# A two-layer hybrid attention trunk on one core: modulation sums of two pieces kept in PSUM, four early column tiles instead of six

**Trace summary.** One profiled execution on the slowest core, in us unless ns is written; L12 is line 12 of the kernel. 1 busy time (PEld: TensorE's weight loads), 2 busy tenths in 40 slices (PEclk: granted clock), 3 DMA queues, 4 the chain that ended last, 5 costly groups with the idle time before them and its releaser, 6 DMA issues.

```text
span 2494.1 us, 36305 instructions
## 1 busy us (share of the span) xinstructions
PE 2335.1 (94%) x12736; PEld 1875.6 (75%) x12736; DVE 1435.8 (58%) x2460; ACT 576.9 (23%) x1114; POOL 1333.2 (53%) x1018
## 2 busy tenths in 40 slices
PE   0798999999999999999998999999999999999996
PEld 0566787877788877777886788787778888787885
DVE  8965654665677775675126155246677776335536
ACT  0211310222233333222024022022232232333001
POOL 6574447544444445555655644654544444554763
PEclk9998999998999999999999999999999999999998
DMA  9855336521122223454315533532222222221532
GB/s 351 307 210 193 121 135 230 172 102 61 67 69 68 72 73 110 155 202 156 100 63 195 197 99 103 184 121 94 69 69 71 73 69 68 69 82 62 193 135 93
DMA packets 94593, 315.92 MB, mean 127 GB/s; under 512 B 10918, under 2 KB 11174, under 8 KB 93382
## 3 DMA queue, kind: packets, MB, share of 16 engines
q1 hardware_dynamic: 86768, 295.46, 34.5%
q10 hardware_dynamic: 7644, 18.16, 2.1%
HBM read 303.86 MB, written 8.39 MB: 125 GB/s over the span
## 4 chain that ended last, share of the span: by engine, by line
PE 70%; DVE 15%; ACT 4%; POOLq 3%; issue 3%; DMA 2%; POOL 2%; DVEq 1%; ACTq 1%; SPq 0%
PE bank L653 14%; PE bank L655 14%; PE bank L654 13%; DVE arena L1715 9%; PE bank L1177 4%; PE bank L1176 4%; PE bank L1175 4%; DVE acc L1715 3%; ACT arena L1205 2%; PE bank L963 2%; PE bank L934 1%; PE bank L617 1%; POOLq L1657 1%; POOL w_lo L1655 1%; DVE tiny L1715 1%
## 5 line engine op out<-in xcount | busy, mean ns | idle before, releaser
L1655 POOL TENSOR_TENSOR w_lo<-ring,w_hi 128x512 fp32r<-128x512 f32 (+1 forms) x632 | 894.5, 1436 | 48.5 <-issue 1.3
L1651 POOL CAST w_hi<-ring 128x1024 fp32r<-128x1024 f32 (+1 forms) x320 | 356.4, 1114 | 1029.9 <-PE bank L655 844.6
L653 PE MATMUL bank<-h_hi,w_hi 128*128 128x512 f32 x1952 | 818.2, 419 | 9.3 <-POOLq L1657 9.3
L655 PE MATMUL bank<-h_hi,w_lo 128*128 128x512 f32 x1952 | 768.3, 394 | 0.0
L654 PE MATMUL bank<-h_lo,w_hi 128*128 128x512 f32 x1952 | 765.5, 392 | 0.0
L653 PEld LDWEIGHTS bank<-h_hi,w_hi 128*128 128x128 f32 x1952 | 370.9, 190 | 91.8 <-issue 15.0
L655 PEld LDWEIGHTS bank<-h_hi,w_lo 128*128 128x128 f32 x1952 | 368.8, 189 | 82.7
L654 PEld LDWEIGHTS bank<-h_lo,w_hi 128*128 128x128 f32 x1952 | 371.0, 190 | 72.5 <-issue 7.2
L1205 ACT ACTIVATE arena<-bank 128x512 f32<-128x512 f32 (+5 forms) x324 | 155.4, 480 | 660.0 <-PE bank L655 217.1
L1715 DVE SCALAR_TENSOR_TENSOR acc<-yT,cact,acc 128x1024 f32<-128x1024 f32 (+1 forms) x144 | 213.2, 1480 | 38.7 <-DMA acc<-in_b_mod 14.7
L1175 PE MATMUL bank<-w_hi,h_hi 128*128 128x512 f32 x448 | 175.7, 392 | 0.8 <-issue 0.8
(11 more groups left out here) (232 smaller groups left out, 2848.0 us busy)
## 6 DMA issues: line engine op xcount, KB each, us to landing
ring<-in_stream SPq DMA_DIRECT2D x352, 512.0 KB, 3.4
yT<-in_stream SPq DMA_DIRECT2D x128, 512.0 KB, 4.6
yT<-in_mod SPq DMA_DIRECT2D x32, 1024.0 KB, 7.8
arena<-in_x ACTq DMA_DIRECT2D x4, 1024.0 KB, 10.3
x_norm<-arena ACTq DMA_DIRECT2D x4, 1024.0 KB, 8.2
arena<-x_norm ACTq DMA_DIRECT2D x4, 1024.0 KB, 10.9
out<-arena SPq DMA_DIRECT2D x3, 1024.0 KB, 3.9
arena<-in_x SPq DMA_DIRECT2D x1, 2048.0 KB, 14.5
```

Of the source, the lines that this page charges most:

```text
L653: mm(PJ[b][:, :], hi, h_hi[:, k, :], start=(k == 0), stop=False)
L655: last = mm(PJ[b][:, :], lo, h_hi[:, k, :], start=False, stop=(k == KT - 1))
L1651: pool.tensor_copy(w_hi[:, par, 0:w], ring[:, slot, 0:w])
L1655: pool.tensor_tensor(w_lo[:, par, at], ring[:, slot, at], w_hi[:, par, at].bitcast(F32), ALU.subtract)
```

**Old kernel.**

| | us |
|---|---|
| median of 3 executions | 2489.19 |
| lowest and highest | 2485.69, 2492.6 |
| the profiled execution, whole | 2496.24 |
| its span, first to last instruction | 2494.1 |

**Task.**

```python
c_act = jax.nn.silu(c)
for l in range(DEPTH):                       # 2
    mod = c_act @ w_mod[l] + b_mod[l]        # w_mod[l]: 2048 x 6144
    shift, scale, gate = jnp.split(mod, 3, axis=-1)
    h = x * (1.0 + scale[:, None, :]) + shift[:, None, :]     # x: 1 x 512 x 2048
    p = h @ w_in[l]                          # columns of all heads, gates and keys
    (nq, nkc, nvc, nks, nvs, nkw, nvw, ng, nz, ...) = _split(p, IN_SPLITS)
    ...                                      # nsa, gated delta rule, stick breaking
    y = jnp.concatenate([y_nsa, y_gdn, y_sb], axis=-1) @ w_out[l]
    x = _layernorm(DEEPNORM_ALPHA * x + (1.0 + gate[:, None, :]) * y, ln_g[l], ln_b[l])
```

**Modification.** The running sums of pieces 1 and 2 no longer stay in SBUF: the first of the 16 additions of a part reads the SBUF sum and writes bank 5 or 6 (`MODS`), the next 14 read and write that bank, the last writes back to SBUF. Banks 5 and 6 were those of early tiles 4 and 5. `EARLY` becomes 4, and tiles 4 and 5 become ordinary column tiles of the first attention group, ahead of the gates' products (tile 4 and half of tile 5) and behind them. The tables are made to fit: narrow loads are j = 0, 1, 6, 9, there are 12 early loads in place of 16, and the lows of pieces 1 and 2 stand ahead of the splits of loads 8 and 11.

```diff
-SIDE_AHEAD = {12: 7, 13: 10, 14: 13, 15: 16, 16: 18, 17: 22}
+SIDE_AHEAD = {8: 7, 9: 10, 10: 12, 11: 12, 12: 12, 13: 13, 14: 14, 15: 16, 16: 18, 17: 22}
...
-EARLY = 6
+EARLY = 4
...
-SMALL_LOADS = (0, 1, 8, 12)
+SMALL_LOADS = (0, 1, 6, 9)
...
-        XB, EB = bank[4], [bank[0], bank[1], bank[2], bank[3], bank[5], bank[6]]
+        XB, EB, MODS = bank[4], bank[0:4], bank[5:7]
...
-            behind_mod = {6: (0,), 8: (1,), 10: (2,), 12: (3,), 20: (4, 5), 24: (6,), 26: (7,), 28: (8,), 30: (9,)}
+            behind_mod = {6: (0,), 8: (1,), 10: (2,), 12: (3,), 20: (4, 5), 24: (6, 7), 28: (8,), 30: (9,)}
...
-            early_tile(0, 4)
-            early_tile(0, 5)
             for k in range(8, 12):
                 early_small(k)
             early_tile(1, 0)
             early_tile(1, 1)
             reduce_piece(2)
-            early_tile(1, 2)
-            turn_x(12)
-            early_tile(1, 3, 0, 2)
...
-            early_tile(1, 5)
+            for i in range(4):
+                turn_x(12 + i)
+                early_tile(1, 2 + i // 2, i % 2 * 2, i % 2 * 2 + 2)
...
                     if early:
-                        pe.wait_ge(S("p_copied"), after("p_copied", 1))
-                        column_tile(0, split_of_group(0, 0) + 2 * EARLY, 0, 0, KT // 4)
+                        load_tile(4)
+                        load_tile(5, 0, KT // 2)
                         gate_sums(0, XB)
-                        column_tile(0, split_of_group(0, 0) + 2 * EARLY, 0, KT // 4, KT // 2)
-                        copied(EARLY - 1)
+                        load_tile(5, KT // 2, KT)
+                        load_tile(6, 0, KT // 2)
...
                         swap_copied(0, kS, 2)
+                        copy_group(4, early_dst[4])
                         swap_copied(1, kW, 4)
+                        copy_group(5, early_dst[5])
...
-                    lows_ahead_of = {2: range(0, 4), 3: range(4, 8), 7: range(8, 12), 12: range(12, 16)}
+                    lows_ahead_of = {2: range(0, 4), 3: range(4, 8), 8: range(8, 12), 11: range(12, 16)}
...
-                    made = stt(sums, mod_ring[:, i % NS, a * w:(a + 1) * w], cact[:, 1, k + a:k + a + 1], sums, M, Ad)
+                    w_a, c_a = mod_ring[:, i % NS, a * w:(a + 1) * w], cact[:, 1, k + a:k + a + 1]
+                    if piece == 0:
+                        made = stt(sums, w_a, c_a, sums, M, Ad)
+                    else:
+                        run = MODS[part][:, :]
+                        made = stt(run if k + a < KT - 1 else sums, w_a, c_a, run if k + a else sums, M, Ad)
```

More of the change, by code:

```diff
@@ L529, in load_early @@
                 else:
-                    pair, quarter = divmod(j - SMALL_LOADS[2], 4)[::-1]
+                    pair, quarter = divmod(j - SMALL_LOADS[2], 3)[::-1]
                     first, cols = STREAM[("C", 0, 0, 2 * (pair - 1), 0)] + 1, slice(quarter * SEQ, (quarter + 1) * SEQ)
@@ L763, in _ @@
             reduce_piece(2)
-            early_tile(1, 2)
-            turn_x(12)
-            early_tile(1, 3, 0, 2)
-            turn_x(13)
-            early_tile(1, 3, 2, 4)
-            turn_x(14)
-            early_tile(1, 4, 0, 2)
-            turn_x(15)
-            early_tile(1, 4, 2, 4)
-            early_tile(1, 5)
+            for i in range(4):
+                turn_x(12 + i)
+                early_tile(1, 2 + i // 2, i % 2 * 2, i % 2 * 2 + 2)
             for k in range(12, 16):
```

**Effect.** The edit hardly moved the run time (+0.45%).

The changed kernel took 2501.62 us (median of 4 executions), the kernel before 2490.35 on the same chip: a ratio of 1.0045, with a 95% interval of 1.0032 to 1.0058. Two more comparisons of the same two kernels gave 2498.87 against 2489.04 (1.0041, 1.0028 to 1.0054) and 2499.93 against 2490.24 (1.0039, 1.0027 to 1.0051). So the change costs 9.7 to 11.3 us. That is slower by 0.39 to 0.45%, though two of the three intervals reach down to 0.27 and 0.28%. It is inside the stated range of 2485 to 2506, and above the forecast of 2496, which had put +6.6.

What follows compares the result with a forecast made beforehand. PE, busy 94% of the span, was taken as the bound. 10.6 us lost by piece 2's tile 0, less 4.0 regained at the gates' products, gave +6.6 on the 2489.19 median: 2495.8, range 2485 to 2506.

Steps and rivals of the forecast that it cites:

- B: Split of load 7, waiting for tile 3: PE stands 5.6 us, slow narrow products take 5.7, piece 1's tile 0 starts at 135.9.
- E: Split of load 10, waiting for piece 1's end, beside DVE's 128x1024 additions: PE waits 7.8 us; piece 2's tile 0 at 165.1.
- A: Opening: bank additions take 0.75 us, POOL's splits and lows end earlier; tile (0,0) starts 2.0 earlier, tile (0,3) ends at 124.6.
- C: Account at piece 1's tile 0: PE 7.9 us early but owing 10.9, so net 3.0 lost.
- D: Piece 1 from tile 0 to its end: 48 matmuls 10.9 us, reduction and turns 3.9, awaited factors 0.6; ends at 151.3.
- F: Piece 2's four tiles end at 177.3; tile 4 waits 1.2 us for tile 2's copy behind the gates, to 178.6.
- G: Gates' products: PE's 2.1 us wait and slow matmuls go; first compression at 207.1, 6.6 later, 4.0 of the loss regained.
- H: Behind the first compression: order unchanged, waits of 2.6 and 5.4 us stand, and the 6.6 loss passes to the end.
- Cheap stalls: Rival, chance 0.13: DVE's additions start after POOL's second split, 5.1 us less loss, so +1.5, 2490.7.
- The slow pace lasts: Rival, chance 0.17: slow matmuls follow each new stall beyond the narrow products, 5.3 us more: +11.9, 2501.1.
- The bank form is slowed too: Rival, chance 0.05: SBUF-to-bank additions take 1.22 us beside POOL, sums end 4.7 after PE asks: +13.3, 2502.5.
- DVE ahead: Rival, chance 0.07: DVE reaches the gates 15 us earlier, later waits of 2.6 and 5.4 vanish: -1.4, 2487.8.

**Why the prediction was right, and where its sizes were off.**

The mechanism held in the steps that it rested on, B and E. B: the wait for the low behind the split of load 7 was 5.36, predicted 5.6; E: 7.82, predicted 7.8. That they are caused by the place of the lows is shown by moving them. The first compression was 7.7 later, predicted 6.6, and the kernel was slower. The direction was put at 0.42 for slower and 0.53 for within 0.3%; the measured +9.7 to +11.3 lies beyond that bound. That 7.7 came so near to 6.6 is in part luck: tile 0 of piece 1 started 3.0 before its predicted place, and from there to the first compression it took 4.0 longer than predicted (75.2 against 71.2).

A, near at its first place, and the rest is the clock. Tile 0 of piece 0 started 2.45 earlier, predicted 2.0: at 96.54, where it stood at 98.99 in the kernel before, whose reduction of piece 1 began at 115.32:

```profile
98.99 0.39 PE L738 MATMUL bank<-h_hi,w_hi 128*128 128x512 f32 x1
...
115.32 0.95 PE L698 MATMUL bank<-cst,acc 128*128 128x1 f32 x8
```

Tile 3 ended at 122.6, predicted 124.6, a gain of 4.0. The further 1.6 came between the reduction of piece 1 and the end of tile 3. This took 11.3 before (from 115.32), at a granted clock of 0.85, since matmuls from 119.08 to 122.5 ran at the slow pace (0.63). It took 9.7 after (from 112.90), at 1.00. That is no gain of the change: in the third execution of the changed kernel the same stretch has such slow matmuls again (114.58 to 117.5).

The bank additions took 0.755, as taken (0.75), and POOL's lows and splits beside them as without DVE. But the bank form is not cheaper in itself, as my comparison of 0.692 with 0.82 suggested. The 0.692 belongs to another form, and the 0.82 is a step with its gap. With POOL idle, the twelve SBUF additions at 65.46 took 0.751 each, and the bank form steps by the same 0.82:

```profile
65.89 9.08 DVE L1708 SCALAR_TENSOR_TENSOR bank<-yT,cact,bank 128x512 f32<-128x512 f32 x11
```

What the bank saves is the sharing with POOL, on both sides. The surcharge for a bank as a source, which the prediction weighed, is not seen either (0.755 against 0.751).

B and C. Of the twelve narrow products only nine ran slowly, and they took 4.8 in place of 5.7. With A, tile 0 of piece 1 started at 132.94 in place of 135.9: 10.9 early and 10.9 owed. The first stall cost all that had been gained and nothing more; I had put a loss of 3.0.

D, too short. From there to the end of piece 1 it took 16.8, predicted 15.4. PE waited only 0.51 there, for the factors. The rest is its pace: between 141.9 and 145.3 matmuls took 0.63 and the turn 1.05, at a granted clock of 0.52. In the second and third executions, which lack this slow stretch, it took 15.4 and 15.2.

E was off in ways that cancelled. It began 1.6 earlier than predicted (149.7) and took 15.6 in place of 13.8: the wait was as long as predicted, but the narrow products behind it took 7.6 in place of 6.0. The reduction and the fetch were early, and the additions began 1.7 behind ACT's issue at 143.02, at 144.75; I had taken 4.2 from the earlier trace rows and got 150.0. The contention was full all the same. Behind the stall the narrow products went at POOL's pace of 1.9 to 2.2 a k-tile, and tile 0 started at 165.33, predicted 165.1.

F, the wrong wait here. I let tile 4 wait for a copy behind DVE's additions. These ended at 166.4, not 174.9, and the wait of 0.69 (1.2 predicted) has another reason: loads of piece 2 hold two tiles, so the copy of tile 2 waits until PE is done with tile 3:

```profile
179.56 1.27 ACT L1196 ACTIVATE arena<-bank 128x512 f32<-128x512 f32 x2 [1.07 <-PE bank L740]
```

The time of the four tiles was 14.2 and not 12.2, since tile 0 of piece 2 began at the slow pace (nine matmuls of 0.63 from 165.33). The wait that I described came in the kernel with the turns early (2.38).

G and H. No wait at the gates' products, as predicted; 27.9 from tile 4 to the first compression, predicted 28.5. Behind it, the scores' wait grew from 5.4 to 7.0 and the other fell from 2.6 to 2.3, but the scores themselves are only 7.3 later, so the loss passes on, as said.

The sums' margin: piece 2's ended at 132.3 (predicted 134), and PE asked at 138.4. They were never waited for.

The rivals. "Cheap stalls" fell, since DVE's additions covered all of the second split. "The slow pace lasts" is partly true, and it is what the forecast missed most: behind the second stall the 12 narrow products and nine matmuls of tile 0 ran slowly, and a stretch of piece 1 did that stood behind no stall (D). "The bank form is slowed too" fell (0.755). "DVE ahead" fell: the wait for the scores did not vanish, it grew. DVE stands idle itself there, for a transfer of what PE's second product gave:

```profile
240.30 0.20 DVE L1708 TENSOR_TENSOR arena<-cmpb,rope_cs 32x31 f32<-32x31 f32 x1 [7.23 <-DMA arena<-cmpb]
```

The clock, told by the granted clock of PE in two stretches of the changed kernel and of the one with both lows moved (stretch, length, PE busy, granted clock, DMA share, GB/s). First the changed kernel, then the other:

```profile
156.00:180.00 24.00, 19.90 (x68) 0.72 0.40 143
```

```profile
156.00:180.00 24.00, 22.47 (x93) 0.91 0.47 164
```

0.72 against 0.91 over 24 us is a difference of 4.6 us of full pace; part of it falls in the wait itself. A stall on PE can cost its own length and then some of this. The Trainium skill, "TensorE: Matmul & The Clock Gate", § Part 1: The HAM clock gate, says that an idle engine falls to 1.2 GHz; the products of 0.60 behind the waits of 5.36 and 7.82 agree.

**What to carry to other kernels.**

Taking work off an engine that is ahead gives nothing by itself. Here the sums in PSUM paid through POOL, which no longer shared with them, and with the right order through 2 us of PE's wait for them. And the filler work that is given up for it may have covered another engine's queue: ask of each item in an in-order queue which event the item *in front of it* waits for, and what stands idle until then. When an order is re-cut, a table of places that was right for six tiles must be worked out anew for four; here one entry moved by one place was worth 5 us. And start heavy SBUF work of one engine after the critical step of the engine that it slows, not beside it (2.48 against 3.95 for the pair of w_lo).

**What the runs showed of the hardware.**

A multiply-add of 128x512 fp32 with a running sum in a PSUM bank takes 0.755 us, in and out of the bank. With all in SBUF it takes 0.751 with POOL idle and 1.22 in the mean beside POOL. POOL runs as if alone beside the bank form (2.49 for a pair of 128x512 subtractions, 2.48 with DVE nearly idle, 3.19 and 4.25 beside SBUF additions of 128x512 and 128x1024). A wait of 2.75 was followed by matmuls at full pace (0.50 for the first), waits of 3.03, 3.83, 4.50 and 5.49 by a first one of 0.79 or 0.80. The length alone does not decide: the wait of 2.1 for the gates' products stood ahead of one of 0.77 too, and the slow stretch at 141.9 in the changed kernel had only a wait of 0.51 ahead of it. And the profiled executions of one kernel differ by 3.3 us (before) and 4.0 (after), while the medians of the kernel before, of 4 to 29 executions, lie within 2: to place a cost of some microseconds, lay profiles side by side by stage, and take the sum from the medians.
